# Delta output's low parts on GpSimd, turns at other gate products, sample shares behind the prompt tiles: one change to a hybrid decoder step

**Profiler page.** The page is one execution under the profiler, slowest core; times in us unless marked ns, Lnnn a source line. Parts: engine busy times, 40 slices in busy tenths (PEclk is TensorE's granted clock), DMA queues, the critical chain, the costliest instruction groups (busy, mean ns, idle before and its releaser), DMA issues.

```text
span 1805.7 us, 32551 instructions
## 1 busy us (share of the span) xinstructions
PE 1761.9 (98%) x13848; PEld 1711.4 (95%) x13848; DVE 730.7 (40%) x1480; ACT 611.4 (34%) x1357; POOL 488.6 (27%) x296
## 2 busy tenths in 40 slices
PE   7999999999999999999999999999999999999997
PEld 6899999999999998898899999999999999999997
DVE  6933814616513133435762265213531253125323
ACT  6623533434334334444343333102320132013313
POOL 1131121311221111111354354323431243224510
PEclk9999999999999999999999999999999999999999
DMA  6333223313325435576443223111211121112212
GB/s 167 98 83 95 67 82 97 105 50 104 87 89 163 157 96 163 178 222 194 146 147 96 68 74 94 58 40 56 89 52 48 53 88 59 47 53 87 83 36 85
DMA packets 243053, 173.98 MB, mean 96 GB/s; under 512 B 20630, under 2 KB 232067, under 8 KB 242524
## 3 DMA queue, kind: packets, MB, share of 16 engines
q1 hardware_dynamic: 207580, 131.28, 24.9%
q10 hardware_dynamic: 35328, 40.62, 6.8%
HBM read 134.14 MB, written 48.15 MB: 101 GB/s over the span
## 4 chain that ended last, share of the span: by engine, by line
PE 91%; DVE 6%; issue 1%; ACT 1%; DMA 1%; POOL 0%; ACTq 0%; DVEq 0%; SPq 0%; POOLq 0%
PE dense L211 44%; PE dense L236 27%; PE dense L2221 5%; PE work L1536 2%; PE work L211 1%; PE work L1585 1%; PE work L1529 1%; PE work L1054 1%; PE work L1546 1%; DVE xs L378 1%; PE work L1159 1%; PE work L1146 0%; PE work L2169 0%; PE work L1156 0%; PE work L1179 0%
## 5 line engine op out<-in xcount | busy, mean ns | idle before, releaser
L200 POOL TENSOR_TENSOR WL<-Wraw,WH 128x1024 fp32r<-128x1024 f32 (+1 forms) x124 | 297.4, 2399 | 958.7 <-ACT WH L195 841.1
L236 PE MATMUL dense<-hH,WH 128*128 128x352 f32 x1104 | 369.7, 335 | 0.5 <-POOL WL L200 0.5
L236 PE MATMUL dense<-hH,WL 128*128 128x352 f32 x1104 | 356.0, 322 | 0.0
L236 PE MATMUL dense<-hL,WH 128*128 128x352 f32 x1104 | 355.1, 322 | 0.0
L211 PE MATMUL dense<-hH,WH 128*128 128x352 f32 x840 | 272.4, 324 | 0.0
L211 PE MATMUL dense<-hL,WH 128*128 128x352 f32 x840 | 269.3, 321 | 0.0
L211 PE MATMUL dense<-hH,WL 128*128 128x352 f32 x840 | 269.2, 321 | 0.0
L211 PE MATMUL dense<-gH,WH 128*128 128x352 f32 x768 | 247.5, 322 | 1.4 <-POOL WL L200 0.8
L211 PE MATMUL dense<-gL,WH 128*128 128x352 f32 x768 | 247.8, 323 | 0.0
L211 PE MATMUL dense<-gH,WL 128*128 128x352 f32 x768 | 247.8, 323 | 0.0
L195 ACT ACTIVATE WH<-Wraw 128x1024 fp32r<-128x1024 f32 (+1 forms) x125 | 129.8, 1038 | 260.9 <-PE dense L211 241.4
(11 more groups left out here) (364 smaller groups left out, 2462.5 us busy)
## 6 DMA issues: line engine op xcount, KB each, us to landing
Wraw<-in_w_in SPq DMA_DIRECT2D x51, 512.0 KB, 4.4
Wraw<-in_w_up SPq DMA_DIRECT2D x32, 512.0 KB, 4.0
Wraw<-in_w_down SPq DMA_DIRECT2D x32, 512.0 KB, 3.6
cache<-in_cache_win SPq DMA_DIRECT2D x20, 512.0 KB, 7.1
qkv_scratch<-fill ACTq DMA_DIRECT2D x54, 176.0 KB, 2.0
raw<-qkv_scratch SPq DMA_DIRECT2D x6, 1584.0 KB, 10.7
out_win_s<-in_cache_win ACTq DMA_DIRECT2D x16, 512.0 KB, 3.9
gb_scratch<-fill ACTq DMA_DIRECT2D x24, 176.0 KB, 3.4
```

Of the source, the lines that this page charges most:

```text
L200: G.tensor_tensor(WL[:, s, 0:k], Wraw[:, s, 0:k], WH[:, s, 0:k].bitcast(F32), ALU.subtract).then_inc(sem("w_split"), 1)
L236: ins = PE.matmul(dense[t][:, 0:TN], w[:, s, k, :], x[:, k, TN * t:TN * t + TN], start=(k == 0 and i == 0), stop=(k == KD - 1 and i == 2))
```

**Old kernel.**

| quantity | before |
|---|---|
| median of 3 runs (range) | 1807.13 us (1804.18 to 1809.42) |
| span of the profiled execution | 1805.7 us |
| TensorE busy in the span | 1761.9 us (98%) |
| VectorE, ScalarE, GpSimd busy | 730.7, 611.4, 488.6 us |
| mean granted TensorE clock | 0.995 |
| TensorE's waits for `prod` at the turns | 6.1 us in three waits |
| GpSimd weight splits of 128 x 1024 | 2399 ns on average (124, some of another shape) |

**Computes.**

```python
# per head slot the three group outputs are combined with weights from their softmax denominators
wts = jax.nn.softmax(jnp.stack(lses), axis=0)
o_b = jnp.sum(wts[..., None] * jnp.stack(outs), axis=0)
o_b = o_b.reshape(B, T, WIDTH_B_OUT)
merged = jax.nn.sigmoid(gate_a) * (o_a @ w_br_a) + jax.nn.sigmoid(gate_b) * (o_b @ w_br_b)
x = x + merged @ w_out
```

**Change tried.** The two subtractions that make the low parts of the delta output move from VectorE to GpSimd, ahead of GpSimd's two weight splits. Both high parts of the delta output stand ahead of the first turned tile in ScalarE's list, and the rest of that list is interleaved differently. The turns come behind other gate pieces: 14, 18, 23, 29, 34, 38 instead of 8, 13, 17, 21, 26, 30 (the seventh stays at 43), and turn 8 moves from behind the delta product of the second token group to behind the `o_b` product of the first. In VectorE's list the sample tokens' shares stand behind all eight prompt tiles instead of behind seven.

```diff
@@ end_pool
             G.memset(ones_all[:], 1.0).then_inc(sem("zeroed"), 1)
+            for x in range(2):
+                pool.wait_ge(sem("oa_hi"), x + 1)
+                G.tensor_tensor(oaL[:, 2 * x:2 * x + 2], oa_in[:, 2 * x:2 * x + 2], oaH[:, 2 * x:2 * x + 2].bitcast(F32), ALU.subtract).then_inc(sem("oa_split"), 1)
             split_lo(pool, N_BR, N_BR, 6)
             split_lo(pool, N_BR + 1, N_BR + 1, 6)
@@ end_scalar
             oa_hi(0)
             ga_out(0, 0)
+            oa_hi(1)
             ob_hi(0)
-            oa_hi(1)
-            ob_hi(1)
             ga_out(0, 1)
-            ob_hi(2, 3)
+            ob_hi(1, 2)
             ga_out(0, 2)
+            ob_hi(3)
+            split_hi(act, N_BR, N_BR, 27, 6)
+            ga_out(1, 0)
             ob_hi(4, 5)
-            ga_out(1, 0)
-            split_hi(act, N_BR, N_BR, 27, 6)
             ga_out(1, 1)
             ob_hi(6)
+            ga_out(1, 2)
+            ob_hi(7)
             act.wait_ge(sem("share_arg"), 2)
             A.activation(share_s, share_s, ACT.Exp).then_inc(sem("share_exp"), 1)
-            ga_out(1, 2)
             split_hi(act, N_BR + 1, N_BR + 1, 28, 6)
-            ob_hi(7)
             gates_set(0, 0)
             ob_hi(8)
@@ end_vector
-            def oa_low(x):
-                dve.wait_ge(sem("oa_hi"), x + 1)
-                V.tensor_tensor(oaL[:, 2 * x:2 * x + 2], oa_in[:, 2 * x:2 * x + 2], oaH[:, 2 * x:2 * x + 2].bitcast(F32), ALU.subtract).then_inc(sem("oa_split"), 1)
...
             made(0)
-            for t in range(1, 6):
+            for t in range(1, NCH):
                 made(t)
                 ob_low(t - 1)
-            oa_low(0)
-            ob_low(5)
-            oa_low(1)
-            made(6)
             dve.wait_ge(sem("own_in"), 16 * 12)
             share_args(dve, st_s, share_s, low_s)
-            ob_low(6)
+            ob_low(7)
             shares_of(dve, 2, st_s, share_s, den_s, low_s)
-            made(7)
             made(8)
-            ob_low(7)
             ob_low(8)
@@ end_tensor
-            turns = {8: 0, 13: 1, 17: 2, 21: 3, 26: 4, 30: 5, 43: 6}
+            turns = {14: 0, 18: 1, 23: 2, 29: 3, 34: 4, 38: 5, 43: 6}
...
                 product(N_BR, t, dense[t], oaH, oaL, 0, NH)
-                if t < 2:
-                    ob_turn(7 + t)
+                if t == 0:
+                    ob_turn(7)
             for t in range(NG):
                 pe.wait_ge(sem("ob_split"), NCH + t // 2)
                 product(N_BR, t, work[t], obH, obL, NH, 2).then_inc(sem("d_done"), 1)
+                if t == 0:
+                    ob_turn(8)
```

**Predicted.** TensorE was taken to set the pace, losing time only waiting for VectorE's rows; 10 to 13 us of new losses against 9 to 10 before made 0 to 3 us longer: 1808.0 us, between 1800.5 and 1811.5.

**After the run.** New time over old: 1.0016, so close to no change.

The changed kernel takes 1809.44 us (median of 20 runs, 1805.99 to 1812.20), the kernel before 1806.49 us (20 runs, 1803.60 to 1811.44). The ratio is 1.0016, with a 95% interval of 1.0010 to 1.0022: about 3 us slower.

A forecast was written before the change was run, and what follows sets the result against it.

The forecast's parts named there:

- Its rival: VectorE slips operations between or beside GpSimd's, turns find rows ready, most of 9 us return: 1799 us; faster by over 0.3%: 0.20.
- The first turn finds its rows ready: TensorE's first turn, six gate products later, comes at about 849.6 us, just after its rows are ready; earlier wait 2.42 us.
- GpSimd's subtractions hold VectorE's two-input operations, 4.9 us each, from the middle of tile 1: From 850.3 us, GpSimd's pair of subtractions holds VectorE for nearly 10 us, where the move saved it 6.
- New waits of 8 to 9 us at tiles 1 and 2: TensorE newly waits 8 to 9 us when it wants tiles 1 and 2, as VectorE is held.
- One or two half-clock stretches, and about 1 us at the last turn: On TensorE after the change: one or two half-clock stretches of 1.4 us, plus about 1 us at the last turn.
- 9 to 10 us were lost before: TensorE's loss before the change: 6.1 us in three waits, plus some 1.4 us for each of two half-clock stretches.
- both sides of the sum: TensorE's expected losses around the change: 10 to 13 us after it, against 9 to 10 us before it.

**Why the prediction was right.**

The main cause: the two subtractions that went to GpSimd shut VectorE out of its operations with both inputs in on-chip memory (SBUF) for most of 9.78 us. VectorE lost 8.35 us in tiles 1 and 2 to be rid of 6.04 us of its own work, and TensorE waited 5.2 us for those two tiles. With GpSimd filling the same memory for 10.23 us at the same place, reading nothing, the kernel took 1801.22 us instead of 1809.44: the exclusion costs 7 to 8 us and turns a gain of about 5 us into a loss of 3. The prediction of 1808.0 us, 0 to 3 us slower than before, rested on this. Its rival, that VectorE slips its operations in between or beside GpSimd's and the kernel takes 1799 us, failed on the same rows; 1801.22 us is what came of it where GpSimd read nothing. Step by step (turns and tiles are counted from 0):

- **The first turn finds its rows ready.** It held: no wait there in any profile of the changed kernel.
- **GpSimd's subtractions hold VectorE's two-input operations, 4.9 us each, from the middle of tile 1.** It held: 9.78 us for the pair, an add of tile 1 held 4.80 us and a product of tile 2 held 4.92. The Trainium skill, page "SBUF — State Buffer", section "Who interferes with whom", says that a VectorE instruction with two inputs in SBUF contends with a GpSimd instruction that reads SBUF and not with one that only writes it. The traces agree on both halves: an add took 4.80 us beside subtractions and 0.42 to 0.43 us beside fills.
- **New waits of 8 to 9 us at tiles 1 and 2.** Too large: 3.19 + 2.00 us, and 6.1 and 6.0 us in two more profiles. Not all of the 8.35 us turned into waiting. An estimate from the rows: the rows of tile 1 would have been ready 1.2 us before TensorE came to turn 1, and the five gate pieces between turns 1 and 2, mostly at half clock, took nearly 2 us more than at full clock while VectorE was held.
- **One or two half-clock stretches, and about 1 us at the last turn.** It held: one in each of three profiles, and 1.20 us. The prediction gives no reason for the last wait; it follows on GpSimd's second weight split, beside which one of VectorE's small operations took 1.73 us instead of 0.15.
- **9 to 10 us were lost before.** Too large as a typical value: it came from one profile with two half-clock stretches. Two more profiles of the same kernel had one and none, with waits of 5.7 and 5.0 us. With about 1.4 us for each half-clock stretch, the loss was 5 to 9 us before, and is 8.3 to 8.9 us after (waits of 6.9 to 7.5 us, one half-clock stretch).

So both sides of the sum were set some 2 to 4 us too high, and the difference, 0 to 3 us (the two ranges, 10 to 13 and 9 to 10, give 0 to 4), came out right at its upper end. That the two errors cancelled is luck; that the move did harm is not, since the hold was larger than the work it replaced.

What did the rest of the change bring? The new places of the turns alone gave 1807.08 us, no difference from before that can be measured: the first turn waited no more, but turn 6 then waited 5.31 us. The move to GpSimd alone gave 1815.18 us, 9 us slower, with waits of 3.3 and 3.1 us and 10.2 us at half clock around the second of them. So the rest of the change (later turns, the shares behind the prompt tiles, ScalarE's new order, which no run takes apart) saved about 6 us of the harm which the move did. With the low parts back on VectorE and all else as changed it was 1807.47 us, no measurable difference from before; there the low parts came so late that the load of the gate columns over the same memory left 13 us later, and one wait of 1.67 us followed on that. As far as these runs show, VectorE's list limits the time from the first of the 48 gate pieces to the second branch column, and what counts is how long that list takes, with the time in which it is held.

What stays open: of the 2.5 us between the average spans of three profiles each, 1.6 us lie between the first of the 48 gate pieces and the second branch column and 0.7 us ahead of them, where both programs do the same work. The first of these pieces starts at 842.0 to 845.4 us among thirteen profiles of programs that do the same work up to it, so chance is enough for the 0.7 us; more profiles would be needed to settle it.

**What to carry to other kernels.**

Before moving an elementwise operation from VectorE to GpSimd, see whether VectorE has operations with two on-chip operands at that time: beside a GpSimd instruction that reads there, the move doesn't relieve VectorE, it holds it, here for 8.35 us to save 6.04. The same goes for what GpSimd does already: its weight splits held VectorE for 1.3 and 1.5 us in the kernel before. Where a wait is set by an engine's whole list, moving the consumer only moves the wait; the low parts spread between VectorE's tiles, with the turns placed where the rows are ready, took 1803.06 us and beat both kernels. And look at who wants the operand's memory next: in a version with the low parts behind the eighth tile the load over that memory left 9 us later than in this one, TensorE waited 2.91 + 3.77 us behind it, and the kernel took 1810.73 us.

**What the runs showed of the hardware.**

- Half clock behind a short wait is not certain. Behind a wait of 2.14 us the granted clock was 0.50 in one profile of the kernel before and stayed at 1.00 in another. From behind the first of two waits (3.33 and 3.13 us, with 3 us of work in between) it stayed at 0.51 for 10.2 us, and behind a single one of 3.33 us, with GpSimd's subtractions cut into eight pieces, it was at half for 5.4 us. A wait's price is therefore read from several profiles.
- A waiting VectorE operation gets in between two GpSimd instructions that stand back to back: the add held 4.80 us ended 0.3 us after GpSimd's first subtraction did, while the second ran on for 4.6 us more, and the subtractions cut into eight pieces let seven operations through one by one.
- VectorE's subtractions with one input from a matmul bank took 0.62 to 0.63 us beside GpSimd's reads and 0.62 to 0.73 us without them.
